# A sixth set of expert weights, in tiles that are idle in the expert stage

## The chip, the cores and the metric

The kernel runs on one core of a Trainium2 chip, as one launch. The metric is the device time of one execution in microseconds (us). A core has five instruction streams that wait for each other by semaphores: PE (TensorE, matrix products), DVE (VectorE), ACT (ScalarE), POOL (GpSimd) and SP (SyncE, which here issues most of the DMA transfers). Transfers are carried out by 16 DMA engines that all queues share.

## The reference: what is computed

One inference step of a two-layer decoder for 256 prompt rows and 32 sample rows (288 tokens, model width 1024), in float32. Each layer is a mixer, then a mixture of experts, both with RMS norm ahead and residual added behind:

```
layer 0 mixer:  z = gelu(h @ w_in); u, v = halves(z); v = rms_norm(v, g_v)
                out = (u * (causal w_s mix of v over 128-row chunks + b_s)) @ w_out
layer 1 mixer:  q, k, v = h @ w_qkv; q, k normed and rotated
                block-sparse attention (blocks of 256, top 3 past blocks + own),
                past keys and values of the sample rows from a paged cache; out @ w_o
both layers:    group = argmax softmax(x @ w_group); 2 best of the 4 experts in it
                y = sum over the 2 experts e of gate_e * (silu(x @ w_gate[e]) * (x @ w_up[e])) @ w_down[e]
```

There are 16 experts per layer. One expert has gate and up weights of 1024 x 256 and down weights of 256 x 1024, that is 3 x 1.049 MB, so a layer's experts are 50 MB that have to be read in full.

## The kernel before, in words

The program is written by hand, engine by engine; the order of instructions on an engine is the order of the code, and semaphores (`S`, `E[l]`, some named apart) tie them together.

**Order of the stages.** Layer 0: input projection to z (weights in `half_a`, then `half_b`), mixing, output projection (`project(0)`, weights `a_w_out` in `half_a`), routing, expert stage, then layer 1: qkv projection, attention with paged keys and values, output projection (`project(KT)`, weights `b_w_o` in `half_b`), routing, expert stage, outputs.

**The expert stage.** Tokens are put into slots, 64 to an expert. Work items q = 0 to 14 are the first 64 tokens of experts 0 to 14; a loop with a count known only at run time (`n_more`, at least 1) does expert 15 and what overflowed. For each item PE runs `gate_up` (L1488, 32 matmuls), `gated_up` of the item before (L1499), a table for the indices three items ahead (L1441), the turning of the gathered rows of the next item (`rows_up`, L1470, 4 transposes) and `down` of the item before (L1510, 8 matmuls). POOL gathers an item's token rows from `h_rows` in HBM two items ahead (L563) and scatters results (L568). `h_rows` itself is written by ACT's queue (L707) after routing's norm, and `h_out` counts its landings.

**The weight buffers.** Five sets are used in turn: item q takes set q mod 5 of `e1, p0, e0, p1, own`. `e0`/`e1` are `ew_in`/`ew_down`; `p0`/`p1` lie in `half_a`/`half_b`; `own` lies in `sq`, `hT` and `tokbuf`, which are free only once logits and `h_rows` are done. SP issues all the loads, one load of 1.049 MB each for gate, up and down. Four sets are loaded ahead of the stage: items 0, 2 and 3 during layer 0's z projections and item 1 (in `half_a`) once the output projection has let go of it; in layer 1 items 1, 2 and 0 as attention frees `half_a` and the `ew` tiles, and item 3 (in `half_b`) after the output projection. `own` comes after `logits` and `h_out`. From then on the load of item q waits for `gate_up` (semaphore `gu`, q - 4) and, for the down part, for `down` (`dn`) of item q - 5, whose buffer it takes (`expert`, L431 to L439). The loop always uses `e1`; its first load waits for 11 items (`holds`).

Around this: in the start `ident_in` and `gains_in` count loads that PE waits for together (L1557, L1558); `chunk_out` and `rows_out` count output writes.

Of the kernel before, what the change touches and what calls it, by code (L numbers as in the profile page):

```python
# [12 lines left out]
P = 128  # L13
# [11 lines left out]
HALF = 512  # L25
# [28 lines left out]
def hybrid_step(nc, t, o):  # L54
    D = t["x_prompt"].shape[2]
    TP = t["x_prompt"].shape[1]
    NB, TS = t["x_sample"].shape[0:2]
    TSA = NB * TS
# [26 lines left out]
    with ExitStack() as ctx:  # L85
# [3 lines left out]
        def sem(name):  # L89
            return ctx.enter_context(nc.semaphore(name))  # L90
# [34 lines left out]
        def landed(home, part, turn):  # L125
# [148 lines left out]
        names = """dispatch h_out ident_in x_row xr_t xr_sb x_in w_v_in const_in small_in gains_in pages_in w_u_in w_out_in  # L274
            fill prep prep_sb xt squared meansq rooted normed
            z z_sb vtok vtok_sb mixed gated proj res chunk_out
# [16 lines left out]
        s_own, s_own_down = sem("s_own"), sem("s_own_down")  # L293


        BUFS = 5

        def weights_of(l, q):

            kind, turns = ("e1", "p0", "e0", "p1", "own")[q % BUFS], q // BUFS + 1  # L300
            over = l * (LAST // BUFS) + turns
            if kind == "own":
                return last_in, last_down, s_own, 32 * over, s_own_down, 16 * over
            u = int(kind[1])
            if kind[0] == "e":
                return [ew_in[u][:, f] for f in range(2)], ew_down[u], E[l][f"w{u}"], 32 * turns, E[l][f"wd{u}"], 16 * turns
            return [pre_in[u][:, f] for f in range(2)], pre_down[u], s_pre[u], 32 * over, s_pre_down[u], 16 * over
# [78 lines left out]
        def _(sp):  # L386
            def load(dst, src, s):
                sp.dma_start(dst, src).then_inc(s, 16)  # L388
# [8 lines left out]
            load(ident, t["consts"][:, cols["ident"]], S["ident_in"])  # L397
# [32 lines left out]

            def expert(l, q, wait):  # L431

                w_in, w_down, s_in, _, s_down, _ = weights_of(l, q)
                if wait:
                    sp.wait_ge(E[l]["gu"], q - BUFS + 1)
                expert_in(l, q, w_in, s_in)
                if wait:
                    sp.wait_ge(E[l]["dn"], q - BUFS + 1)
                expert_down(l, q, w_down, s_down)  # L439

            def expert_own(l):

                w_in, w_down, s_in, _, s_down, _ = weights_of(l, BUFS - 1)
                sp.wait_ge(S["logits"], l + 1)
                sp.wait_ge(S["h_out"], 16 * NT * (l + 1))
                expert_in(l, BUFS - 1, w_in, s_in)
                sp.wait_ge(E[l]["xt"], 1)
                expert_down(l, BUFS - 1, w_down, s_down)
# [24 lines left out]
            expert(0, 0, False)  # L473
            expert(0, 2, False)
# [4 lines left out]
            expert(0, 3, False)  # L479

            sp.wait_ge(S["vtok_sb"], 2 * NT)
            sp.dma_start(o["chunk"].rearrange("l b t d -> (l b t) d"), tokbuf[0:TSA, CH, :]).then_inc(S["chunk_out"], 16)
            sp.wait_ge(S["proj"], KT)
            expert(0, 1, False)
# [34 lines left out]
            sp.wait_ge(S["pv"], 6)  # L519
            expert(1, 1, False)  # L520
            sp.wait_ge(S["pv"], 7)
            expert(1, 2, False)
            sp.wait_ge(S["pv"], 8)
            expert(1, 0, False)
            sp.wait_ge(S["proj"], 2 * KT)
            expert(1, 3, False)
# [7 lines left out]
            sp.wait_ge(S["rows_out"], 64)  # L534
            sp.wait_ge(S["chunk_out"], 16)
# [114 lines left out]
        def _(act):  # L650
# [138 lines left out]
            act.wait_ge(S["chunk_out"], 16)  # L789
# [45 lines left out]
            act.wait_ge(S["chunk_out"], 16)  # L835
# [34 lines left out]
            act.wait_ge(S["rows_out"], 64)  # L870
# [473 lines left out]
        def _(pe):  # L1344
# [84 lines left out]
            def experts(l):  # L1429
# [50 lines left out]
                def gate_up(q, w_in, s, landed_in, free):  # L1480

                    u = u_of(q)
                    pe.wait_ge(s, landed_in)
                    pe.wait_ge(el["xt_sb"], q + 1)
                    upto(pe, el["hid"], free)
                    for k in range(KT):
                        for f in range(2):
                            mm = pe.matmul(PS[f * SLOT:(f + 1) * SLOT, 2 + u, 0:EF], x_slotsT[:, u, k % 4, k // 4, :],  # L1488
                                           w_in[f][:, k, :], start=(k == 0), stop=(k == KT - 1))
                    mm.then_inc(el["gu"], 1)  # L1490
# [11 lines left out]
                def down(q, w_down, s, landed_down, free):  # L1502

                    u = u_of(q)
                    pe.wait_ge(s, landed_down)
                    pe.wait_ge(el["ht_sb"], q + 1)
                    upto(pe, el["y_sb"], free)
                    for f in range(FB):
                        for half in range(2):
                            mm = pe.matmul(PS[half * SLOT:(half + 1) * SLOT, 5 + u, :], hidT[:, f, :],  # L1510
                                           w_down[:, f, half * HALF:(half + 1) * HALF], start=(f == 0), stop=(f == FB - 1))
                    mm.then_inc(el["dn"], 1)
# [36 lines left out]
                with pe.Fori(0, more) as i:  # L1549
                    q = i + LAST  # L1550
                    gate_up(q, [ew_in[1][:, f] for f in range(2)], el["w1"], 32 * i + 32 * (LAST // BUFS + 1), q)
                    table_of(q + 2)
                    gated_up(q)
                    down(q, ew_down[1], el["wd1"], 16 * i + 16 * (LAST // BUFS + 1), q)
                    rows_up(q + 1, 16 * i + gathered(LAST + 2)[1], q + 1)

            pe.wait_ge(S["ident_in"], 16)  # L1557
            pe.wait_ge(S["gains_in"], 16 * 5)  # L1558
# [283 lines left out]
def constants(TP, NB, TS, past):  # L1842
# [40 lines left out]
    c[:, cols["holds"]] = np.where(np.arange(11) == 0, 11, 15 + np.arange(11))  # L1883
# [38 lines left out]
```

## Time and profile before

| | us |
|---|---|
| median of 3 runs | 702.25 (701.89 to 703.86) |
| profiled execution, its own time | 700.85 |
| its span | 699.1 |
| PE busy in the span | 613.1 (88%) |
| DVE, ACT, POOL busy | 274.7 (39%), 143.6 (21%), 117.3 (17%) |
| HBM read, written | 178.45 MB, 13.50 MB (275 GB/s over the span) |

The table is of the whole span. What decides about a change of buffers is seen only in stages: in the timeline, "[2.41 <-DMA x]" behind a row says that the engine stood idle 2.41 us ahead of it and that the transfer x ended the wait. "PEclk" is the granted TensorE clock as a share of 2.4 GHz; matmuls at the lower of its two levels, 1.2 GHz, take about twice as long. "GB/s" is what the DMA engines moved.

### The profile page before, as it was taken

To read this page: it belongs to the slowest core of one execution; us is meant where nothing else is said; L and a number is where in the kernel's file an instruction comes from. 1 tells how busy PE (TensorE), PEld (TensorE's weight loads), DVE (VectorE), ACT (ScalarE), POOL (GpSimd) and SP (SyncE) were. 2 spreads that over 40 slices of the span, in tenths; PEclk is the share of its full clock that TensorE was granted. 3 is DMA by queue.
4 is the path that set the end of the run, shared out by engine and by line. 5 is a ranking of instruction groups with operands and counts; after the bars stand their busy time and mean duration, and the time that the engine had idled before them with its cause. 6 is when DMAs were issued, how large, how long until landed. Compare 5 with 4: busy or idle time off the path is not lost. (4 is left out here: it accounts for less than half of the span.)

```text
span 699.1 us, 11201 instructions
## 1 busy us (share of the span) xinstructions
PE 613.1 (88%) x4061; PEld 407.3 (58%) x4061; DVE 274.7 (39%) x829; ACT 143.6 (21%) x322; POOL 117.3 (17%) x175
## 2 busy tenths in 40 slices
PE   3999999978999988599999996985997899998850
PEld 1777787745555544476666674564773556554420
DVE  2221231144633422535775777340014463342224
ACT  4012101152111111312111554321015211111100
POOL 0000000001233221004322411230000123232210
PEclk9999999989999998789999999998898999999985
DMA  8995104068799993699423666589926879999535
GB/s 340 287 360 201 41 0 188 0 249 324 314 411 410 412 410 140 257 387 368 146 69 121 221 218 234 181 312 389 412 93 250 316 287 412 412 411 413 233 129 203
DMA packets 60820, 184.59 MB, mean 264 GB/s; under 512 B 12142, under 2 KB 12832, under 8 KB 56542
## 3 DMA queue, kind: packets, MB, share of 16 engines
q1 hardware_dynamic: 49022, 153.17, 57.3%
q0 software_dynamic: 10400, 26.00, 10.0%
q10 hardware_dynamic: 1344, 4.72, 1.8%
q8 instruction: 32, 0.52, 0.3%
q14 instruction: 22, 0.18, 0.1%
HBM read 178.45 MB, written 13.50 MB: 275 GB/s over the span
## 5 line engine op out<-in xcount | busy, mean ns | idle before, releaser
L1362 PE MATMUL PS<-hT,half_b 128*128 128x288 f32 x384 | 101.9, 422 | 6.7 <-DMA half_b<-in_b_w_o 6.7
L1362 PEld LDWEIGHTS PS<-hT,half_b 128*128 128x128 f32 x384 | 74.4, 198 | 29.1 <-issue 7.8
L563 POOL DMA_INDIRECT zT<-h_rows,where x33 | 34.2, 1036 | 244.9 <-DMA h_rows<-tokbuf 136.4
L1362 PE MATMUL PS<-hT,half_a 128*128 128x288 f32 x256 | 69.0, 425 | 0.0
L568 POOL DMA_INDIRECT y_rows<-zT,where x33 | 33.5, 1015 | 158.8 <-ACT zT L739 153.7
L1488 PE MATMUL PS<-ew_in,zT 128*64 128x256 f32 x480 | 57.7, 396 | 2.6 <-DMA ew_in<-in_moe_w_up 1.9
L1362 PEld LDWEIGHTS PS<-hT,half_a 128*128 128x128 f32 x256 | 49.0, 196 | 17.8 <-DVE zT L1208 2.8
L1062 DVE COPY zT<-PS 128x128 f32<-128x128 f32 x33 | 9.6, 292 | 112.3 <-PE PS L1499 106.7
L1488 PEld LDWEIGHTS PS<-ew_in,zT 128*64 128x64 f32 x480 | 37.6, 143 | 25.0 <-issue 11.0
L739 ACT COPY zT<-PS 128x512 f32<-128x512 f32 x33 | 19.3, 586 | 100.7 <-PE PS L1510 100.7
L992 DVE TENSOR_SCALAR zT<-lanes,slots 128x128 bf16<-128x128 bf16 (+1 forms) x222 | 39.0, 247 | 1.8 <-DVE slots L1095 1.3
L732 ACT ACTIVATE zT<-PS 64x256 f32<-64x256 f32 x33 | 12.5, 377 | 117.1 <-PE PS L1488 117.1
L892 DVE TENSOR_TENSOR xT<-PS,xT 128x288 f32<-128x288 f32 x16 | 7.3, 458 | 68.3 <-PE PS L1362 68.3
L1510 PE MATMUL PS<-ew_down,zT 128*64 128x512 f32 x120 | 32.4, 664 | 1.3 <-issue 1.3
L1050 DVE TENSOR_TENSOR zT<-PS,gains_rows 128x512 f32<-128x512 f32 x35 | 24.2, 692 | 19.8 <-PE PS L1470 18.9
L1362 PE MATMUL PS<-zT,half_a 128*128 128x288 f32 x128 | 31.8, 407 | 0.0
L1470 PE MATMUL PS<-cst,zT 128*128 128x128 f32 x140 | 27.1, 318 | 0.9 <-ACT zT L744 0.7
L1362 PEld LDWEIGHTS PS<-zT,half_a 128*128 128x128 f32 x128 | 24.0, 190 | 6.3
L1488 PE MATMUL PS<-sq,zT 128*64 128x256 f32 x96 | 23.5, 400 | 2.5 <-DMA hT<-in_moe_w_up 2.4
L1488 PE MATMUL PS<-half_b,zT 128*64 128x256 f32 x192 | 23.5, 401 | 1.9 <-DMA half_b<-in_moe_w_up 1.9
L1470 PEld LDWEIGHTS PS<-cst,zT 128*128 128x128 f32 x140 | 20.0, 210 | 6.8 <-issue 3.2
L1488 PE MATMUL PS<-hT,zT 128*64 128x256 f32 x96 | 23.4, 400 | 0.0
(314 smaller groups left out, 883.7 us busy)
## 6 DMA issues: line engine op xcount, KB each, us to landing
ew_in<-in_moe_w_gate SPq DMA_DIRECT2D x15, 1024.0 KB, 16.4
ew_in<-in_moe_w_up SPq DMA_DIRECT2D x15, 1024.0 KB, 18.0
ew_down<-in_moe_w_down SPq DMA_DIRECT2D x15, 1024.0 KB, 16.5
half_b<-in_moe_w_gate SPq DMA_DIRECT2D x6, 1024.0 KB, 12.8
half_b<-in_moe_w_up SPq DMA_DIRECT2D x6, 1024.0 KB, 15.6
half_b<-in_moe_w_down SPq DMA_DIRECT2D x6, 1024.0 KB, 12.2
half_a<-in_moe_w_gate SPq DMA_DIRECT2D x6, 1024.0 KB, 12.1
half_a<-in_moe_w_up SPq DMA_DIRECT2D x6, 1024.0 KB, 13.1
```

The lines of the kernel that those rows point to most:

```text
L563: pool.indirect_dma_start(out=x_slots[:, u, :], out_offset=None, in_=h_dram.rearrange("t (h n) -> (t h) n", h=2), in_offset=bass.IndirectO ...
L568: pool.indirect_dma_start(out=y_dram[l].rearrange("t k (h n) -> (t k h) n", h=2), out_offset=bass.IndirectOffsetOnAxis(ap=where[:, r, 1:2] ...
L732: act.activation(silu, PS[0:SLOT, 2 + u_of(q), 0:EF], ACT.Silu).then_inc(el["silued"], 1)
L739: act.copy(y_slots[:, u, :], PS[:, 5 + u, :]).then_inc(el["y_sb"], 1)
L892: dve.tensor_tensor(xT[:, ob, :], PS[:, 4 + ob % 3, 0:T], xT[:, ob, :], ALU.add).then_inc(S["res"], 1)
L992: last = dve.tensor_scalar(hot_of(q)[0:m, c, k, :], lanes[0:m, :], slots[0:m, c, k:k + 1], -float(SLOT * q) if isinstance(q, int) else 0.0 ...
L1050: dve.tensor_tensor(x_slotsT[:, u].rearrange("p j h n -> p (j h) n"), PS[:, u, :].rearrange("p (m n) -> p m n", n=SLOT), gains_rows[:, l, ...
L1062: dve.tensor_copy(hidT, PS[:, 4, 0:FB * SLOT].rearrange("p (f n) -> p f n", f=FB)).then_inc(el["ht_sb"], 1)
L1362: mm = pe.matmul(PS[:, bank, 0:T], w[:, k, col:col + P], src[:, k, :], start=(k == 0), stop=(k == KT - 1))
L1470: mm = pe.transpose(PS[:, u, j * P:(j + 1) * P], x_slots[:, u, bass.ds(j, P, 4)], ident)
L1488: mm = pe.matmul(PS[f * SLOT:(f + 1) * SLOT, 2 + u, 0:EF], x_slotsT[:, u, k % 4, k // 4, :], w_in[f][:, k, :], start=(k == 0), stop=(k == ...
L1510: mm = pe.matmul(PS[half * SLOT:(half + 1) * SLOT, 5 + u, :], hidT[:, f, :], w_down[:, f, half * HALF:(half + 1) * HALF], start=(f == 0), ...
```

## The change

A sixth set, `idle`, is added. Its gate part takes `xT`, its up part `shared` (6 of the 8 row blocks) and `probT` (2), its down part `ws_both` and the last 1024 columns of `half_b`. The order of the sets is `e0, p1, p0, e1, idle, own`, so `idle` serves items 4 and 10 and `own` items 5 and 11, and the load of item q waits for `gate_up` and `down` of item q - 6. Items 0 to 3 are loaded at the places where four items were loaded before, but in layer 0 item 2 and in layer 1 item 1 is now the one that comes after the output projection. Item 4's up and down are loaded ahead of the stage: in layer 0 after the gating (`gated`), in layer 1 after attention's last transposes (`ot`), with the second half of down after the projection. Its gate part is loaded after `logits`, ahead of `own`. `holds` starts at 10. `ident_in` is merged into `gains_in`, `chunk_out` into `rows_out`.

```diff
-        BUFS = 5
+        BUFS = 6
+        KINDS = ("e0", "p1", "p0", "e1", "idle", "own")
+        idle_in = [[(0, KT, xT_flat[:, 0:KT * EF])],
+                   [(0, 4, shared[:, 0:4 * EF]), (4, 6, shared[:, 4 * EF:6 * EF]), (6, KT, probT_flat[:, 0:2 * EF])]]
+        idle_down = [ws_flat[:, 0:D], half_b[:, n_item + D:n_item + 2 * D]]
...
-            kind, turns = ("e1", "p0", "e0", "p1", "own")[q % BUFS], q // BUFS + 1
-            over = l * (LAST // BUFS) + turns
+            kind, turns = KINDS[at], q // BUFS + 1
+            over = l * len(range(at, LAST, BUFS)) + turns
+            if kind == "idle":
+                return w_in, w_down, s_idle, 64 * over, s_idle_down, 32 * over
...
-            load(ident, t["consts"][:, cols["ident"]], S["ident_in"])
+            load(ident, t["consts"][:, cols["ident"]], S["gains_in"])
...
+            def idle_gate(l, e):
+                load(idle_in[0][0][2].rearrange("p (h n) -> p h n", h=2),
+                     t["moe_w_gate"][l, e].rearrange("(h p j) n -> p h (j n)", h=2, p=P), s_idle)
+            def idle_up(l, e):
+                rows = t["moe_w_up"][l, e].rearrange("(h p j) n -> p h (j n)", h=2, p=P)
+                for k0, k1, x in idle_in[1]:
+                    load(x, rows[:, k0 // 4, (k0 % 4) * EF:(k0 % 4 + k1 - k0) * EF], s_idle)
+            def idle_down_rows(l, e, which=range(FB)):
+                rows = t["moe_w_down"][l, e].rearrange("(p k) n -> p k n", p=P)
+                for f in which:
+                    load(idle_down[f], rows[:, f, :], s_idle_down)
...
             def experts(l):
+                sp.wait_ge(S["logits"], l + 1)
+                idle_gate(l, IDLE)
                 expert_own(l)
...
-                    free = sp.value_load(holds[0:1, bass.ds(i, 1)], min_val=11, max_val=N_MAX - 1)
+                    free = sp.value_load(holds[0:1, bass.ds(i, 1)], min_val=LAST - BUFS + 1, max_val=N_MAX - 1)
...
             expert(0, 0, False)
-            expert(0, 2, False)
+            expert(0, 3, False)
...
-            expert(0, 3, False)
+            expert(0, 1, False)
...
+            sp.wait_ge(S["gated"], KT)
+            idle_up(0, IDLE)
+            idle_down_rows(0, IDLE)
             sp.wait_ge(S["proj"], KT)
-            expert(0, 1, False)
+            expert(0, 2, False)
             experts(0)
...
             sp.wait_ge(S["pv"], 6)
-            expert(1, 1, False)
-            sp.wait_ge(S["pv"], 7)
             expert(1, 2, False)
-            sp.wait_ge(S["pv"], 8)
+            sp.wait_ge(S["pv"], 7)
             expert(1, 0, False)
-            sp.wait_ge(S["proj"], 2 * KT)
+            sp.wait_ge(S["pv"], 8)
             expert(1, 3, False)
+            sp.wait_ge(S["ot"], NG)
+            idle_up(1, IDLE)
+            idle_down_rows(1, IDLE, (0,))
+            sp.wait_ge(S["proj"], 2 * KT)
+            idle_down_rows(1, IDLE, (1,))
+            expert(1, 1, False)
             experts(1)
...
-    c[:, cols["holds"]] = np.where(np.arange(11) == 0, 11, 15 + np.arange(11))
+    c[:, cols["holds"]] = np.where(np.arange(11) == 0, 10, 15 + np.arange(11))
```

On PE only the operands of `gate_up` and `down` change (`w_in(f, k)` and `w_down(f)` return slices of the set's tiles).

SP's queue between layer 0's output projection and its expert stage, before: the row with `half_a` gate is item 1, `sq` is item 4 (`own`), `ew_in` is item 5.

```order
L482 DMA out_chunk<-tokbuf 32x1024
L388 DMA half_a<-in_moe_w_gate 128x2x1024
L388 DMA half_a<-in_moe_w_up 128x2x1024
L388 DMA half_a<-in_moe_w_down 128x2048
L388 DMA sq<-in_moe_w_gate 128x2x1024
L388 DMA hT<-in_moe_w_up 128x2x1024
L388 DMA tokbuf<-in_moe_w_down 128x2048
L388 DMA ew_in<-in_moe_w_gate 128x2x1024
```

The same place now: `half_a` is item 2, `shared`, `probT`, `ws_both`, `half_b` and `xT` are item 4, `sq` is item 5, `ew_in` is item 6.

```order
L544 DMA out_chunk<-tokbuf 32x1024
L418 DMA shared<-in_moe_w_up 128x1024
L418 DMA shared<-in_moe_w_up 128x512
L418 DMA probT<-in_moe_w_up 128x512
L418 DMA ws_both<-in_moe_w_down 128x1024
L418 DMA half_b<-in_moe_w_down 128x1024
L418 DMA half_a<-in_moe_w_gate 128x2x1024
L418 DMA half_a<-in_moe_w_up 128x2x1024
L418 DMA half_a<-in_moe_w_down 128x2048
L418 DMA xT<-in_moe_w_gate 128x2x1024
L418 DMA sq<-in_moe_w_gate 128x2x1024
L418 DMA ew_in<-in_moe_w_gate 128x2x1024
```

Five loads of item 4 have come in ahead of `half_a`, its gate stands ahead of `sq`, and the first load that waits for an expert to finish is that of item 6 and no longer that of item 5 (the up and down rows of `sq`'s item, between the last two, are left out).

SP's queue ahead of layer 1's stage, before: `ew_in` and `ew_down` are item 0, `half_b` item 3, `sq` item 4.

```order
L388 DMA ew_in<-in_moe_w_gate 128x2x1024
L388 DMA ew_in<-in_moe_w_up 128x2x1024
L388 DMA ew_down<-in_moe_w_down 128x2048
L388 DMA half_b<-in_moe_w_gate 128x2x1024
L388 DMA half_b<-in_moe_w_up 128x2x1024
L388 DMA half_b<-in_moe_w_down 128x2048
L388 DMA sq<-in_moe_w_gate 128x2x1024
```

The same place now: `ew_in` and `ew_down` are item 3, the five rows after them and `xT` item 4, the `half_b` rows with 2x1024 and 2048 columns item 1, `sq` item 5.

```order
L418 DMA ew_down<-in_moe_w_down 128x2048
L418 DMA shared<-in_moe_w_up 128x1024
L418 DMA shared<-in_moe_w_up 128x512
L418 DMA probT<-in_moe_w_up 128x512
L418 DMA ws_both<-in_moe_w_down 128x1024
L418 DMA half_b<-in_moe_w_down 128x1024
L418 DMA half_b<-in_moe_w_gate 128x2x1024
L418 DMA half_b<-in_moe_w_up 128x2x1024
L418 DMA half_b<-in_moe_w_down 128x2048
L418 DMA xT<-in_moe_w_gate 128x2x1024
L418 DMA sq<-in_moe_w_gate 128x2x1024
```

After the output projection there are now one load of 0.52 MB and one of 1.05 MB more ahead of `sq`, and the item that comes last is item 1.

## Rows read from the trace of the kernel before

**Rows 1.** Who PE waited for: us in total, times, longest us; expert weights only.
```profile
PE PS L1488 <- DMA hT<-in_moe_w_up: 2.4, 1, 2.4
PE PS L1488 <- DMA half_b<-in_moe_w_up: 1.9, 1, 1.9
PE PS L1488 <- DMA ew_in<-in_moe_w_up: 1.9, 1, 1.9
```

**Rows 2.** Timeline of PE, layer 0's expert stage: start us, us, engine, line, operation.
```profile
170.23 3.67 PE L1488 MATMUL PS<-half_a,zT 128*64 128x256 f32 x32 [0.88 <-DVE zT L1050]
...
250.72 3.62 PE L1488 MATMUL PS<-half_b,zT 128*64 128x256 f32 x32
254.28 0.45 PE L1499 MATMUL PS<-cst,zT 64*128 64x64 f32 x2
...
260.00 0.69 PE L1488 MATMUL PS<-sq,zT 128*64 128x256 f32 x1 [2.41 <-DMA hT<-in_moe_w_up]
...
265.25 0.45 PE L1499 MATMUL PS<-cst,zT 64*128 64x64 f32 x2
...
276.69 3.39 PE L1510 MATMUL PS<-ew_down,zT 128*64 128x512 f32 x8 [0.43 <-issue]
```

**Rows 3.** Timeline of PE, layer 1's expert stage.
```profile
620.22 0.75 PE L1470 MATMUL PS<-cst,zT 128*128 128x128 f32 x4
...
629.37 3.62 PE L1488 MATMUL PS<-ew_in,zT 128*64 128x256 f32 x32
632.92 0.45 PE L1499 MATMUL PS<-cst,zT 64*128 64x64 f32 x2
...
638.20 5.36 PE L1488 MATMUL PS<-half_b,zT 128*64 128x256 f32 x32 [1.95 <-DMA half_b<-in_moe_w_up]
643.49 0.45 PE L1499 MATMUL PS<-cst,zT 64*128 64x64 f32 x2
...
650.53 0.45 PE L1499 MATMUL PS<-cst,zT 64*128 64x64 f32 x2
...
667.91 3.67 PE L1488 MATMUL PS<-ew_in,zT 128*64 128x256 f32 x32 [1.92 <-DMA ew_in<-in_moe_w_up]
```

**Rows 4.** Windows: stretch, us, busy us of engines, PEclk, DMA share, GB/s.
```profile
120.00:140.00 20.00, 20.00 (x96) 15.19 (x95) 2.29 (x5) 2.06 (x6) 0.00 (x0) 1.00 0.00 0
175.00:180.00 5.00, 5.00 (x39) 2.73 (x39) 3.44 (x15) 0.59 (x1) 1.09 (x2) 1.00 0.31 104
185.00:255.00 70.00, 70.00 (x551) 41.17 (x547) 27.85 (x116) 10.01 (x21) 22.53 (x22) 1.00 1.02 411
566.00:650.00 84.00, 81.78 (x620) 47.26 (x620) 32.81 (x135) 11.36 (x24) 23.63 (x24) 0.98 1.02 408
```

**Rows 5.** Timeline of SP's DMA issues ahead of the two expert stages.
```profile
141.79 0.38 SPq L388 DMA_DIRECT2D half_a<-in_moe_w_gate  x1
...
157.12 0.37 SPq L388 DMA_DIRECT2D sq<-in_moe_w_gate  x1
...
526.12 0.37 SPq L388 DMA_DIRECT2D half_b<-in_moe_w_gate  x1
```

**Rows 6.** Timeline: ACT's first write of h_rows in layer 0.
```profile
147.26 0.35 ACTq L707 DMA_DIRECT2D h_rows<-tokbuf  x1
```

**Rows 7.** Timeline of POOL: gathers of token rows.
```profile
157.93 1.21 POOL L563 DMA_INDIRECT zT<-h_rows,where  x1 [136.43 <-DMA h_rows<-tokbuf]
...
542.40 1.10 POOL L563 DMA_INDIRECT zT<-h_rows,where  x1 [71.77 <-DVE where L1004]
...
612.67 1.03 POOL L563 DMA_INDIRECT zT<-h_rows,where  x1 [0.30 <-issue]
```

**Rows 8.** Timeline of PE: where the first gathered rows are turned, layers 0 and 1.
```profile
168.60 0.75 PE L1470 MATMUL PS<-cst,zT 128*128 128x128 f32 x4
...
553.74 0.75 PE L1470 MATMUL PS<-cst,zT 128*128 128x128 f32 x4
```

**Rows 9.** The tile h_rows: from issue to landing of what reads or writes it.
```profile
DMA to landing us min/median/max: 2.1/6.7/7.5
```

More of the change, by code:

```diff
@@ new lines, in hybrid_step, with tiles_of_kind, w_in @@
+        ws_flat = ws_both[:, :, :].rearrange("p a n -> p (a n)")
+        idle_in = [[(0, KT, xT_flat[:, 0:KT * EF])],
+                   [(0, 4, shared[:, 0:4 * EF]), (4, 6, shared[:, 4 * EF:6 * EF]), (6, KT, probT_flat[:, 0:2 * EF])]]
+        idle_down = [ws_flat[:, 0:D], half_b[:, n_item + D:n_item + 2 * D]]
+        def tiles_of_kind(kind):
+            if kind == "idle":
+                def w_in(f, k):
+                    for k0, k1, x in idle_in[f]:
+                        if k0 <= k < k1:
+                            return x[:, (k - k0) * EF:(k - k0 + 1) * EF]
+                return w_in, lambda f: idle_down[f]
+            if kind == "own":
+                pieces, down = last_in, last_down
+            else:
+                u = int(kind[1])
+                whole_in, down = (ew_in[u], ew_down[u]) if kind[0] == "e" else (pre_in[u], pre_down[u])
+                pieces = [whole_in[:, f] for f in range(2)]
+            return lambda f, k: pieces[f][:, k, :], lambda f: down[:, f, :]
@@ L304, in weights_of @@
             u = int(kind[1])
             if kind[0] == "e":
-                return [ew_in[u][:, f] for f in range(2)], ew_down[u], E[l][f"w{u}"], 32 * turns, E[l][f"wd{u}"], 16 * turns
-            return [pre_in[u][:, f] for f in range(2)], pre_down[u], s_pre[u], 32 * over, s_pre_down[u], 16 * over
+                return w_in, w_down, E[l][f"w{u}"], 32 * turns, E[l][f"wd{u}"], 16 * turns
+            return w_in, w_down, s_pre[u], 32 * over, s_pre_down[u], 16 * over
         LAST = NE - 1
@@ L431, in expert @@
+            def idle_down_rows(l, e, which=range(FB)):
+                rows = t["moe_w_down"][l, e].rearrange("(p k) n -> p k n", p=P)
+                for f in which:
+                    load(idle_down[f], rows[:, f, :], s_idle_down)
             def expert(l, q, wait):
-                w_in, w_down, s_in, _, s_down, _ = weights_of(l, q)
+                _, _, s_in, _, s_down, _ = weights_of(l, q)
+                kind = KINDS[q % BUFS]
                 if wait:
                     sp.wait_ge(E[l]["gu"], q - BUFS + 1)
-                expert_in(l, q, w_in, s_in)
+                if kind == "idle":
+                    idle_gate(l, q)
+                    idle_up(l, q)
+                elif kind == "own":
+                    expert_in(l, q, last_in, s_in)
+                else:
+                    u = int(kind[1])
+                    expert_in(l, q, [(ew_in if kind[0] == "e" else pre_in)[u][:, f] for f in range(2)], s_in)
@@ L437, in expert @@
                 if wait:
                     sp.wait_ge(E[l]["dn"], q - BUFS + 1)
-                expert_down(l, q, w_down, s_down)
+                if kind == "idle":
+                    idle_down_rows(l, q)
+                elif kind == "own":
+                    expert_down(l, q, last_down, s_down)
+                else:
+                    expert_down(l, q, (ew_down if kind[0] == "e" else pre_down)[u], s_down)
+            IDLE = KINDS.index("idle")
             def expert_own(l):
-                w_in, w_down, s_in, _, s_down, _ = weights_of(l, BUFS - 1)
+                q = KINDS.index("own")
+                _, _, s_in, _, s_down, _ = weights_of(l, q)
@@ L869, in _ @@
             root_rows(1)
-            act.wait_ge(S["rows_out"], 64)
+            act.wait_ge(S["rows_out"], 80)
             scaled_rows(1)
@@ L1550, in experts @@
                     q = i + LAST
[L1551 removed]
+                    gate_up(q, tiles_of_kind("e1")[0], el["w1"], 32 * i + 32 * (LAST // BUFS + 1), q)
                     table_of(q + 2)
                     gated_up(q)
[L1554 removed]
+                    down(q, tiles_of_kind("e1")[1], el["wd1"], 16 * i + 16 * (LAST // BUFS + 1), q)
                     rows_up(q + 1, 16 * i + gathered(LAST + 2)[1], q + 1)
[L1557 to L1558 removed]
+            pe.wait_ge(S["gains_in"], 16 * 6)
             pe.transpose(PS[:, 6, 0:5 * KT + 2], gain_rows[:, :], ident[0:5 * KT + 2, 0:5 * KT + 2]).then_inc(S["prep"], 1)
```

35 lines of the change are left out of this document (20 added, 15 removed).

## The prediction

> **What bounds the kernel now.** I read three views in this order: PE's waits, PE's timeline through the two expert stages, and the windows of the same stages. PE is busy for 88% of the span, so a gain has to come from places where it stands still or is slow. Its waits for expert weights are only three [rows 1]: 2.4, 1.9 and 1.9 us. The reader is to see in the timeline where they lie.
>
> In layer 0, PE does one item after another at a fixed pace: item 1's gate_up starts at 170.23 and item 13's at 250.72 [rows 2], so (250.72 - 170.23) / 12 = 6.71 us an item, and none of them waits for weights. Item 14 does: it was due at 257.43 and started at 260.00, because the up part of its load had not landed. After the wait its first matmul takes 0.69 us; the granted clock has fallen to its lower level, 1.2 GHz, and the item's gate_up lasts 265.25 - 260.00 = 5.25 us where item 13's lasted 254.28 - 250.72 = 3.56. In layer 1 item 12 starts on time at 629.37, and item 13 waits [rows 3].
>
> The windows say why the last items are late and not the first. From 185 to 255 the DMA engines move 411 GB/s with a busy share of 1.02, and 408 from 566 to 650 [rows 4]: they are full. An item's 3 x 1.049 MB of weights alone take 3.146 / 0.411 = 7.65 us there, more than PE's 6.71. The weights fall behind by about a microsecond an item, plus what gathers and scatters take, and the sets loaded beforehand are used up just before the end. Yet at 175 to 180 the engines move only 104 GB/s, and from 120 to 140 nothing [rows 4]: early loads wait for free buffers, not for the engines.
>
> **The change part by part.** *The sixth set.* The load of item 5 used to wait for item 0's gate_up and down; now that of item 6 waits for the same events. PE's early pace is unchanged, so from the first such wait on, the queue carries at the same times the same number of bytes, one item further on. Item 14 then lands when item 13 did, and item 13 when item 12 did. The bytes for that, 3.146 MB a layer, come into the idle time ahead of the stage (item 4's up and down) and into the gap after `logits` (its gate, and `own` behind it).
>
> Layer 0: item 13 started without a wait, so its place in the queue had landed by 250.72; item 14 is due at 257.43, 6.7 us later. Layer 1: item 13's place landed at 638.20 [rows 3]; item 14 is due at 629.37 + 2 x 6.71 = 642.79, 4.6 us later. Both waits go. The gain is what the ends of item 14's gate_up move by:
> layer 0: 265.25 - (257.43 + 3.56) = 4.26 us, of which 2.57 is lateness and 1.69 the lower clock;
> layer 1: 650.53 - (642.79 + 632.92 - 629.37) = 650.53 - 646.34 = 4.19 us, of which 638.20 - 636.08 = 2.12 is item 13's lateness, (643.49 - 638.20) - 3.55 = 1.74 its slow clock, and 0.33 lateness of item 14 itself.
> What is late next in layer 1 is the loop: its second turn waits 1.92 us for `ew_in` [rows 3]. That load waits for the first turn's gate_up, with one buffer whatever the number of sets, so the 1.92 stays. The first turn's load moves one place forward with the rest, and PE reaches it about 4.2 us earlier; an item takes 7.65 us of the queue, so it keeps a margin.
>
> *What is moved ahead of own.* This is the price of the plan. The gate load of item 4 is issued after logits, before ACT writes `h_rows` at 147.26 [rows 6]. In this trace those writes come behind the 3.146 MB issued at 141.79, and `own`, which waits for them, is issued at 157.12 [rows 5]. If the engines serve in order of issue, 1.049 MB more costs 1.049 / 0.411 = 2.55 us there, and in layer 1, with half of down as well, 1.573 / 0.411 = 3.83 us. The first gather of POOL is queued behind that wait. It is issued at 157.93 and 542.40 [rows 7], and PE turns its rows at 168.60 and 553.74 [rows 8], 10.67 and 11.34 us later; a gather lands in at most 7.5 [rows 9]. Margins of 3.2 and 3.8 us cover the delays, the second only just (there the gather waited last for an index, so not all of the delay reaches it). I take 0. With the cover gone, all of 2.55 + 3.83 = 6.4 us would be lost. Below zero nothing can come of it, since it only adds bytes.
>
> The Trainium skill's page "DMA: Bandwidth & Descriptors" (Queues, rings and completion order) says that each DMA engine takes turns between the queue rows that have work. By it the writes of ACT's queue would share with SP's backlog and the delay would be under 2.55 us; here, 9.9 us from first write to `own`, it looks like waiting in line, and by either the sum stays the same.
>
> *The item that comes last.* In layer 0 it is now item 2, a pace later than item 1 was. In layer 1 it is item 1 with half of item 4's down ahead of it, 3.67 MB from 526.12 [rows 5], 8.9 us at 411 GB/s, with 27.6 us until item 1's rows are even turned at 553.74. Cost 0. Item 4's other parts (2.1 MB, 5.1 us) are issued in layer 0 into the stretch with no traffic at all; cost 0, and 0 too if they took twice as long.
>
> *Smaller pieces.* An `idle` set takes six loads, with rows of 2 and 4 KB for 4 and 8. At 0.37 us an issue [rows 5] three more cost SP 1.1 us of its 6.71. No row of before shows such rows inside an expert stage: between 0 and, if its 1.57 MB that are cut finer ran at half rate, 3.8 us of queue time for item 10, against margins of 4.6 and more. I take 0.
>
> *Merged signals.* PE's two waits at the start and SP's two at the end end with the later one, as before; under 0.1 us in all, taken as 0. PE's matmuls keep number and shape.
>
> Sum: -(4.26 + 4.19) = -8.45 us. Against the profiled execution's own 700.85 (span 699.1 and 1.75 around it) this is 692.4; that execution lies 1.4 below the median of the runs, so the same step from 702.25 gives **693.8 us**.
>
> **The rivals.**
>
> *Waits go, slow clock stays (697.2).* The 1.69 + 1.74 = 3.43 us of slow matmuls might come back somewhere: all that follows begins earlier, and stretches at 1.2 GHz occur in the loop as well, where one down takes 3.39 us [rows 2]. Then only 8.45 - 3.43 = 5.02 us are won. For it: that down stands behind a wait of only 0.43 us. Against it: with no waits, the items from 185 to 255 had a granted clock of 1.00 throughout [rows 4].
>
> *Slow stretches lessen elsewhere too (690.4).* The mirror of it: two stretches of about 1.7 us each in the loops or in attention fall where PE waits anyway; -8.45 - 3.4 = -11.9.
>
> *The change doesn't do what it says (702.3).* If the queue, not the buffers, already sets item 14's arrival from the start, delayed `own` eats what was loaded ahead, and item 14 lands as before. Against it speaks the window at 175 to 180 with 104 GB/s: there is room in the queue.
>
> *The first gather becomes late (700.2).* 693.8 + 6.4, when both delays reach PE whole.
>
> *All gathers become late (slower, 713.8).* One mechanism: gathers run on the same engines as the weights. They have little margin: the one issued at 612.67 was turned at 620.22 [rows 3, 7], 7.55 us later, and rows that land 7.5 us after issue [rows 9] just make it; that transposition was due one pace after the one before and came 0.2 late. If a deeper weight queue makes each of items 5 to 14 in both layers 1 us late, 20 x 1.0 - 8.45 = +11.5. It decides from 8.45 / 20 = 0.42 us an item. Against it: the queue was full for 70 us in layer 0 [rows 4] and the median landing was still 6.7 us [rows 9], and by the argument above the backlog at a given time is the same, only one item on.
>
> The same page of the Trainium skill (same section) says that a semaphore's increment lands only after every earlier write of that DMA engine, across its queues. That is this rival's mechanism: gathers would signal behind the weights. The trace agrees only in so far as landings are 6.7 us with the queue full; no run here shows them grow with the backlog.
>
> **How the numbers follow.** Forecast 0.70 (its own range 692.1 to 695.5, one slow stretch of 1.7 us more or less); waits only 0.12; slow stretches lessen too 0.06; no effect 0.04; first gather late 0.03; all gathers late 0.05. About 0.3%, 2.1 us, is what a measurement of this kernel can tell from no change. Faster: 0.70 + 0.12 + 0.06 = 0.88. Within 0.3%: 0.04 + 0.03 = 0.07. Slower: 0.05. The range of 8 in 10 takes in the forecast's range, the waits-only case with a microsecond of spread upward and a part of the case below: 691.0 to 698.4; it leaves out about 0.15.
>
> **What would show it.** Right: items 1 to 14 of both stages at an even 6.71 us in PE's timeline, none of PE's waits for the weights of items 13 and 14, item 14's gate_up of 3.6 us; `own` issued 2 to 4 us later than before after the routing; the wait of 1.9 us for `ew_in` in the second turn of layer 1's loop still there. Wrong: a wait for `xT`, `shared` or `half_a` on L1556; a wait at the first turned rows (the cover of the first gather gone); transposes of gathered rows that start late again and again (all gathers); or an even stage with slow matmuls in the loops, which would be the first rival.

## The result, and the profile after

The changed kernel takes 690.43 us (median of 4 runs, 689.0 to 691.56) and the kernel before, in 4 runs beside it, 702.07: ratio 0.984, 95% interval [0.981, 0.986]. The forecast was 693.8 with a range of 691.0 to 698.4. The sign and the mechanism are as forecast; the time lies 3.4 us under the forecast and 0.6 under the range. Measured twice more, with more runs, the change gives 0.988 [0.985, 0.991] and 0.988 [0.986, 0.990], some 8.2 us by the ratio. All 15 runs of the changed kernel have a median of 691.75 and a mean of 691.88, all 62 of the kernel before 701.35 and 701.25, 9.4 to 9.6 us apart, with 0.9 to either side from their scatter (twice the error of the difference of the means, standard deviations 1.32 and 2.34). So 8.45 is not far off, the first measurement is the largest of three, and the question is what came on top.

The profiled execution after took 691.56 (span 689.9), to be set against 700.85 (span 699.1). PE's waits for expert weights first: line, waited for, us in total, times, longest.

```profile
PE PS L1556 <- DMA ew_in<-in_moe_w_up: 2.5, 1, 2.5
```

Of the three waits for expert weights [rows 1] one is left, that of the loop's second turn, as forecast.

PE's timeline of the changed kernel in layer 0 (start us, us, engine, line, operation); L1556, L1567 and L1578 are what L1488, L1499 and L1510 were:

```profile
171.84 3.67 PE L1556 MATMUL PS<-half_b,zT 128*64 128x256 f32 x32 [0.88 <-DVE zT L1118]
...
252.33 3.62 PE L1556 MATMUL PS<-half_b,zT 128*64 128x256 f32 x32
255.89 0.45 PE L1567 MATMUL PS<-cst,zT 64*128 64x64 f32 x2
...
259.04 3.62 PE L1556 MATMUL PS<-half_a,zT 128*64 128x256 f32 x32
262.59 0.45 PE L1567 MATMUL PS<-cst,zT 64*128 64x64 f32 x2
...
274.03 1.94 PE L1578 MATMUL PS<-ew_down,zT 128*64 128x512 f32 x8 [0.43 <-issue]
```

Item 1 starts at 171.84, item 13 at 252.33: (252.33 - 171.84) / 12 = 6.71 us an item as before, and item 14 follows at 259.04, one pace later, with 3.55 us in place of 5.25. From the start of item 1 to the end of item 14's gate_up it is 90.75 us against 265.25 - 170.23 = 95.02 [rows 2]: 4.27 us less, where 4.26 was forecast.

The same in layer 1, from item 12 on:

```profile
625.03 3.62 PE L1556 MATMUL PS<-ew_in,zT 128*64 128x256 f32 x32
...
631.73 3.62 PE L1556 MATMUL PS<-half_b,zT 128*64 128x256 f32 x32
...
638.43 3.62 PE L1556 MATMUL PS<-half_a,zT 128*64 128x256 f32 x32
641.99 0.45 PE L1567 MATMUL PS<-cst,zT 64*128 64x64 f32 x2
...
659.57 6.24 PE L1556 MATMUL PS<-ew_in,zT 128*64 128x256 f32 x32 [2.48 <-DMA ew_in<-in_moe_w_up]
668.05 3.57 PE L1578 MATMUL PS<-ew_down,zT 128*64 128x512 f32 x8 [0.43 <-issue]
671.54 0.75 PE L1538 MATMUL PS<-cst,zT 128*128 128x128 f32 x4
```

From item 12 to the end of item 14's gate_up it is 16.96 us against 650.53 - 629.37 = 21.16 [rows 3]: 4.20 less, where 4.19 was forecast. But the loop's second turn now runs its whole gate_up at the lower clock: 6.24 us where it was 3.67.

The windows after (stretch, us, busy us of engines, PEclk, DMA share, GB/s), for the stretches that answer to [rows 4]:

```profile
120.00:140.00 20.00, 20.00 (x95) 15.23 (x94) 2.29 (x5) 2.05 (x6) 0.00 (x0) 1.00 0.12 48
176.00:181.00 5.00, 5.00 (x42) 2.90 (x40) 4.02 (x16) 0.59 (x1) 0.79 (x1) 1.00 0.22 61
186.00:256.00 70.00, 70.00 (x549) 41.07 (x546) 28.13 (x117) 9.72 (x21) 22.20 (x22) 1.00 1.03 410
561.00:642.00 81.00, 80.70 (x629) 47.16 (x625) 32.80 (x135) 11.54 (x24) 24.07 (x24) 1.00 1.01 403
```

The queue is as full as before in both stages, 410 and 403 GB/s. What has changed is that 48 GB/s move ahead of the stage where nothing moved, that early in the stage 61 move where 104 did, and that the granted clock in layer 1's stage is 1.00 and no longer 0.98.

SP's issue of item 4's gate and the two of `own` after:

```profile
145.84 0.37 SPq L418 DMA_DIRECT2D xT<-in_moe_w_gate  x1
...
159.37 0.37 SPq L418 DMA_DIRECT2D sq<-in_moe_w_gate  x1
...
539.12 0.37 SPq L418 DMA_DIRECT2D sq<-in_moe_w_gate  x1
```

ACT's first writes of `h_rows` now stand at 148.13 and 527.28:

```profile
148.13 0.35 ACTq L775 DMA_DIRECT2D h_rows<-tokbuf  x1
...
527.28 0.33 ACTq L775 DMA_DIRECT2D h_rows<-tokbuf  x1
```

In layer 0 `own` comes 11.24 us after the first write, before 157.12 - 147.26 = 9.86 [rows 5, 6]: 1.4 us later. In layer 1 it comes 11.84 us after it, before 540.63 - 531.60 = 9.03, so 2.8 us later; the two rows of the kernel before:

```profile
531.60 0.33 ACTq L707 DMA_DIRECT2D h_rows<-tokbuf  x1
...
540.63 0.37 SPq L388 DMA_DIRECT2D sq<-in_moe_w_gate  x1
```

PE at the first gathered rows, layers 0 and 1:

```profile
170.22 0.75 PE L1538 MATMUL PS<-cst,zT 128*128 128x128 f32 x4
...
549.25 0.75 PE L1538 MATMUL PS<-cst,zT 128*128 128x128 f32 x4
```

Neither row has a wait in front of it, as in [rows 8]: the cover of the first gather held. Its rows are:

```profile
160.17 1.21 POOL L631 DMA_INDIRECT zT<-h_rows,where  x1 [138.77 <-DMA h_rows<-tokbuf]
...
539.85 1.10 POOL L631 DMA_INDIRECT zT<-h_rows,where  x1 [73.60 <-DMA h_rows<-tokbuf]
```

The 10.67 and 11.34 us from issue to use [rows 7, 8] have shrunk to 10.05 and 9.40. In layer 1 it is now the write of `h_rows` and no longer an index that the gather waits for last. Landings of the tile have a median of 6.9 us, before 6.7 [rows 9]; the longest took 9.3, before 7.5.

**Where the 9.2 us of the two spans went.** At item 1 of layer 0 the profile after is 171.84 - 170.23 = 1.61 us behind. Layer 0's items win 4.27. Its loop wins another 1.45: the down that took 3.39 [rows 2] takes 1.94. Between the loop and item 12 of layer 1 0.23 are won, then the items win 4.20. Layer 1's loop gives 1.46 back (its last row ended at 679.37 before and ends at 672.29). That is 7.08 us at PE's last matmul; behind it, in the few microseconds in which the results are read back and added, another 2.12 come. The 1.61 at the start are not the change: item 1 starts between 170.2 and 172.7 in seven traces with five sets and between 170.4 and 172.0 in seven with six. For the last 2.12 the prediction has no term.

That place, in the profile before: SP issues the three loads of `y_rows`, and DVE makes its first sum of 128 rows.

```profile
682.58 1.52 SPq L388 DMA_DIRECT2D tokbuf<-y_rows  x3
...
691.21 1.23 DVE L1339 TENSOR_TENSOR tokbuf<-tokbuf,zT 128x1024 f32<-128x1024 f32 x1 [2.54 <-DMA tokbuf<-y_rows]
```

And after:

```profile
675.83 1.29 SPq L418 DMA_DIRECT2D tokbuf<-y_rows  x3
...
681.93 1.23 DVE L1407 TENSOR_TENSOR tokbuf<-tokbuf,zT 128x1024 f32<-128x1024 f32 x1 [0.30 <-DMA zT<-y_rows]
```

From issue to sum it is 8.63 us before and 6.10 after, with the same transfers. Call this the tail.

### The profile page after: what moved, and what is told of

Its sections match the earlier page's. It is cut to its first block and busy times, and to the rows that moved or that the text cites. A ratio compares the mean times of both kernels' runs of the same rounds, so it can differ in the third digit from the quotient of the medians.

```text
span 689.9 us, 11212 instructions
## 1 busy us (share of the span) xinstructions
PE 613.2 (89%) x4061; PEld 409.1 (59%) x4061; DVE 274.6 (40%) x829; ACT 143.4 (21%) x322; POOL 117.0 (17%) x175
## 5 line engine op out<-in xcount | busy, mean ns | idle before, releaser
L1556 PE MATMUL PS<-ew_in,zT 128*64 128x256 f32 x416 | 53.2, 414 | 3.2 <-DMA ew_in<-in_moe_w_up 2.5
L1556 PEld LDWEIGHTS PS<-ew_in,zT 128*64 128x64 f32 x416 | 34.6, 150 | 23.5 <-issue 11.5
L1578 PE MATMUL PS<-ew_down,zT 128*64 128x512 f32 x104 | 27.5, 651 | 1.3 <-issue 1.3
L1556 PE MATMUL PS<-half_b,zT 128*64 128x256 f32 x192 | 21.8, 380 | 1.7 <-DVE zT L1118 1.7
L1281 DVE RECIPROCAL rec<-std 128x288 f32<-128x288 f32 x12 | 23.3, 1942 | 0.0
L848 ACT ACTIVATE zT<-PS 128x288 f32<-128x288 f32 x16 | 6.6, 410 | 78.0 <-PE PS L1430 78.0
```

What stands on the lines that cost most here:

```text
L1281: dve.reciprocal(rec[:, h % 2, :], std[:, h % 2, :]).then_inc(S["hrec"], 1)
```

## The experiments

Twelve more measurements on three chips, each with runs of the kernel before beside it.

**Both kernels again.** No edit.

> The changed kernel, once more, unchanged. Theory 'waits' (what is won is the waits for the weights of items 13 and 14 with the slow clock behind them, 8.1 to 8.5 us by both traces, and the other 3 us of the first measurement are chance of low-clock stretches and of the last loads): 8 to 10 us faster than the kernel before, ratio 0.986 to 0.989. Rival 'more than the waits' (something else in the change brings 3 us every time): 11 to 12.5 us faster, ratio 0.982 to 0.984. In its trace both expect items 1 to 14 at an even 6.71 us an item in both stages.

> The kernel before once more, for a second trace of it. All theories: 700 to 704 us; the waits of 2.4 us at item 14 of layer 0 and of about 2 us at item 13 of layer 1 are there again. Theory 'waits': stretches at the lower clock outside those two places, and the time of the last loads of y_rows, differ from the first trace by 1 to 3 us.

> The changed kernel, unchanged, timed once more beside the others of this call. The first measurement gave 11.6 us, the second 8.6 (medians). Theory 'waits' (8.1 to 8.5 us from the waits of items 13 and 14, the rest chance): 7 to 10 us faster, ratio 0.986 to 0.990. Theory 'waits and tail' (besides these, the last loads of y_rows go through 1.2 us sooner every time, since the traces of the five-set kernels show a gap in them and the two of the six-set kernel don't): 9 to 10.5 us. Rival 'more than the waits': 11 to 12.5. In the trace the waits theory leaves the last loads open (6 to 8.6 us from their issue to the first 128-row sum); 'waits and tail' wants 6.0 to 6.2.

The changed kernel takes 692.96 and 691.59 us, where the kernel before takes 701.55 and 700.68: ratios 0.9884 and 0.9881, a smaller gain than the first 0.9838. So part of the first result's 11.6 us was the scatter of its 4 runs a side. One run of the kernel before by itself gave 700.76. The tail is 6.81 us in it, and 6.03 and 5.98 in the changed kernel.

**Order and signals alone.** All of the change except the sixth set:

```diff
-        BUFS = 6
-        KINDS = ("e0", "p1", "p0", "e1", "idle", "own")
+        BUFS = 5
+        KINDS = ("e1", "p1", "p0", "e0", "own")
```

with the loads of item 4 (`idle_gate`, `idle_up`, `idle_down_rows`) left out and `holds` at 11.

> All of the change but the sixth set: five sets in the order e1, p1, p0, e0, own, the new order of items ahead of the stage (item 2 last in layer 0, item 1 in layer 1), the merged signals, the operands by slices. Theory 'waits': no difference, within 1 us of the kernel before, the waits of items 13 and 14 still there. Rival 'more than the waits': 2 to 4 us faster, from the order or the signals.

702.58 us, ratio 1.001 [0.999, 1.004]. PE's waits in it:

```profile
PE PS L1546 <- DMA hT<-in_moe_w_up: 4.6, 2, 2.4
PE PS L1546 <- DMA ew_in<-in_moe_w_up: 3.1, 2, 1.8
```

The late items are back, and so is the wait of the loop; order and merged signals are worth nothing that these runs can tell, as forecast. The tail is 7.49 us: they don't shorten it either.

**The waits alone, first try.** The kernel before; item 13's three loads take 16 of 128 partitions, so that the queue has room for item 14 (the rest of the tile keeps the weights of expert 8, so the results are not the reference's).

```diff
+                rows = slice(0, 16 if isinstance(e, int) and e == 13 else P)
-                    load(dst[f].rearrange("p (h j) n -> p h (j n)", h=2), ...
+                    load(dst[f].rearrange("p (h j) n -> p h (j n)", h=2)[rows], ...
```

> The kernel before with five sets, but of expert 13's weights only 16 of 128 partitions are loaded in each layer (0.39 MB instead of 3.15 MB; the rest of the tile keeps expert 8's weights, so this expert's results are not the reference's). Nothing else of the change. It takes away the waits of items 13 and 14 without a sixth set. Theory 'waits': it wins what the waits are worth, 8.45 us by the sum, ratio 0.987 to 0.989, and the same as after_again within 1 us. Rival 'more than the waits': it wins 8.45, and after_again wins 3 us more than it.

703.52 us, ratio 1.003 [1.001, 1.005]: slower. The waits for weights at items 13 and 14 are gone, but gathers are late in their place. PE's timeline, layers 0 and 1:

```profile
255.00 1.03 PE L1472 MATMUL PS<-cst,zT 128*128 128x128 f32 x4 [4.21 <-DMA zT<-h_rows,where]
...
639.87 0.75 PE L1472 MATMUL PS<-cst,zT 128*128 128x128 f32 x4 [3.49 <-DMA zT<-h_rows,where]
```

The window of 12 us in which these loads are carried out, and SP's longest issue in it, here and in the kernel before:

```profile
242.00:254.00 12.00, 8.32 (x68) 4.59 (x64) 3.45 (x13) 1.34 (x3) 3.06 (x3) 1.00 1.03 192
```

```profile
246.11 5.10 SPq L388 DMA_DIRECT2D ew_down<-in_moe_w_down  x1
```

```profile
247.04 3.94 SPq L388 DMA_DIRECT2D ew_down<-in_moe_w_down  x1
```

192 GB/s at a busy share of 1.03, where the kernel before moves 409 at the same share in the same window. Of the 192 x 12 = 2.30 MB only 0.39 are item 13's; had the other 1.91 gone at 409 GB/s, in 4.7 us, item 13's would have taken the remaining 7.3, about as long as its whole load at 409 (3.146 / 0.409 = 7.7; an estimate). An SP issue is long with a full queue in the kernel before as well. The experiment says nothing on the waits; it shows what loads on 16 partitions do to the gathers beside them, while the queue of the kernel before, just as full, makes none that late.

**The waits alone, second try.** The kernel before; item 13's loads take an eighth of the columns on all 128 partitions.

```diff
+                part = slice(0, 128 if isinstance(e, int) and e == 13 else 1024)
-                    load(dst[f].rearrange("p (h j) n -> p h (j n)", h=2), ...
+                    load(dst[f].rearrange("p (h j) n -> p h (j n)", h=2)[:, :, part], ...
```

> The kernel before with five sets, but of expert 13's weights only 1/8 of the columns is loaded in each layer, on all 128 partitions (0.39 MB instead of 3.15 MB; the rest of the tile keeps expert 8's weights, so its results are not the reference's). It mends light13, whose loads of 16 partitions brought the full queue down to 143 to 250 GB/s for 12 us and made a gather 4.2 us late. Theory 'waits': without that the waits at items 13 and 14 go and 8.45 us are won, ratio 0.986 to 0.990, the same as the changed kernel within 1.5 us. 'Waits and tail': 1.2 us less than the changed kernel, gap in the last loads still there. Rival: gathers wait again, no gain.

693.01 us, ratio 0.990 [0.988, 0.992]: 6.9 us by the ratio, 7.7 by the medians (700.68 before). PE's timeline in layer 0:

```profile
250.72 3.62 PE L1490 MATMUL PS<-half_b,zT 128*64 128x256 f32 x32
254.27 0.45 PE L1501 MATMUL PS<-cst,zT 64*128 64x64 f32 x2
...
257.42 0.38 PE L1490 MATMUL PS<-sq,zT 128*64 128x256 f32 x1
...
260.97 0.45 PE L1501 MATMUL PS<-cst,zT 64*128 64x64 f32 x2
```

Item 14 starts at 257.42, the very time for which the prediction had it due, and its gate_up takes 3.55 us. The kernel with five sets and no late item stands at the forecast of 693.8 within its runs (691.94 to 696.46). Its tail is 8.21 us. So the late items with their low clock are worth 6.9 us here, with an interval of 5.5 to 8.5 by the ratio's, and the 8.45 lies at its upper end; what the changed kernel has beyond that lies elsewhere. (The edit takes 2.75 MB a layer off the queue, so it is no exact copy of what the sixth set does.)

**The depth without loading ahead.** The changed kernel, with all of item 4 loaded behind `own`:

```diff
             def experts(l):
-                sp.wait_ge(S["logits"], l + 1)
-                idle_gate(l, IDLE)
                 expert_own(l)
+                idle_gate(l, IDLE)
+                idle_up(l, IDLE)
+                idle_down_rows(l, IDLE)
```

> The changed kernel with six sets, but nothing of item 4's weights ahead of the expert stage: its gate, up and down are issued behind own's loads. Theory 'waits' by the queue's order (depth of the buffers decides; there is room for 2.1 MB more in the gap after the first items, and item 14 keeps 1.5 to 3 us of its margin): the same as the changed kernel within 1 us, items 1 to 14 at an even pace. Rival 'preload' (the 2.1 MB a layer that are loaded during the projections are what wins): the queue is 2.1 MB, 5.1 us, longer at its end, item 14 waits 0 to 1 us in layer 0 and 1 us in layer 1 with the clock behind it, 2 to 5 us slower than the changed kernel.

691.69 us, ratio 0.988 [0.986, 0.990], the same as the changed kernel beside it (691.59), with 1.3 us to either side from the scatter of the two. The only wait for expert weights that it has, and SP's first issues of `own` and of item 4:

```profile
PE PS L1550 <- DMA ew_in<-in_moe_w_up: 2.2, 1, 2.2
```

```profile
157.12 0.37 SPq L418 DMA_DIRECT2D sq<-in_moe_w_gate  x1
...
160.99 0.45 SPq L418 DMA_DIRECT2D xT<-in_moe_w_gate  x1
```

What counts is how many sets there are, not that one of them is loaded early. Its `own` is issued when it was before, and the delay that this avoids is worth nothing, as the prediction's 0 for it says.

**Where SP's last issues stand.** The first five traces with five sets have tails of 8.63, 6.81, 7.49, 6.33 and 8.21 us and SP rows (its three issues) of 1.52 or 1.53 us, the first five with six sets 5.96 to 6.10 and 1.28 or 1.29. Two edits to the kernel before that leave its work as it is: 24 increments of an unused semaphore on SP in a stretch in which it waits, and the first loads of gains cut into 15 in place of 5.

```diff
+            for _ in range(24):
+                sp.sem_inc(S["held"], 1)
             expert(0, 0, False)
```

> The kernel before, with 24 increments of an otherwise unused semaphore on SP in a stretch where SP waits, ahead of expert 0's loads: every later instruction of SP stands 24 places further on. It tells apart two reasons for the last loads of y_rows, which took 6.3 to 8.6 us from SP's issue to the first sum of 128 rows in five runs with five sets, and 5.96 to 6.1 us in five runs with six. Theory A (where these three issues stand in SP's instruction stream): the tail falls to about 6.0 us, with issues of 1.28 us in place of 1.52, and the time to about 700 us. Theory B (the number of transfers issued before, or what these did): the tail stays at 6.3 to 8.6 with issues of 1.52 us, and the time stays within 0.3% of the kernel before.

> The kernel before, with the loads of the two layers' first and second gains cut into 8 and 4 pieces: 10 transfers more on SP, all in the first microseconds, nothing else changed. Theory A (the place of the three last issues in SP's stream, or the number of transfers ahead of them, which the sixth set raises by 12): the tail of the last loads may fall to about 6.0 us. Theory B (what the sixth set itself does): the tail stays at 6.3 to 8.6 us. Theory C (chance): as B, and the six-set runs of this call show tails over 6.3 too. By A the time falls by some 1.5 us less what the start pays for 10 issues (about 0.5 us each at most, 5 us, if they lie on the way of the first transposes); by B and C it stays or rises by that.

> The changed kernel, with the same 24 increments on SP ahead of expert 0's loads. Theory A (place in SP's instruction stream): the tail may grow from 6.0 us to 7 or 8.5, with issues of 1.52 us, and the time by 1.5 us to some 693. Theory B (what the sixth set does) and theory C (the number of transfers): the tail stays at 6.0 us, the time at 690 to 692.

The tail of the two is 6.00 and 5.67 us, from SP's row to the sum; the first of them:

```profile
685.47 1.29 SPq L388 DMA_DIRECT2D tokbuf<-y_rows  x3
```

```profile
691.47 1.23 DVE L1341 TENSOR_TENSOR tokbuf<-tokbuf,zT 128x1024 f32<-128x1024 f32 x1
```

So five sets can have the short tail without any new buffer, and with no more transfers than before, as theory A has it. What goes with it stands in the table of DMA queues, restricted to the tail (queue, kind: packets, MB, share). Before, 682.5 to 691.2:

```profile
q10 hardware_dynamic: 332, 1.17, 39.5%
q1 hardware_dynamic: 361, 1.24, 37.9%
q14 instruction: 1, 0.01, 0.4%
```

With the 24 increments, 685.4 to 691.4:

```profile
q1 hardware_dynamic: 255, 0.91, 49.6%
q10 hardware_dynamic: 228, 0.80, 34.3%
```

After, 675.8 to 681.9:

```profile
q1 hardware_dynamic: 256, 0.92, 47.2%
q10 hardware_dynamic: 231, 0.82, 35.0%
```

In the kernel before one packet of instructions is fetched (q14, 0.01 MB) among the last loads; in the others none. It is not gone: each of these kernels fetches 22 such packets. With the 24 increments the one from the tail comes some 50 us ahead of these loads, at 630 to 640, where the kernel before has none:

```profile
q14 instruction: 1, 0.01, 0.2%
```

In the changed kernel, whose stream on SP is longer too, it comes at 620 to 626, where again the kernel before has none. So the place in SP's stream decides when this fetch comes. The tie to the tail holds for all fourteen traces: the five with a fetch there have tails of 6.33 to 8.63 us and SP rows of 1.52 or 1.53, the nine without have 5.67 to 6.10 and 1.28 or 1.29. The Trainium skill's page "Runtime: NRT & Kernel Launch" (Instruction fetch mechanics) says that a sequencer fetches its next block by a DMA queue of its own while it runs on, and that crossing a block is mostly hidden. Where the fetch falls among the last loads these traces don't agree: the means of the tail are 7.49 and 5.95, 1.5 us at the end of the kernel. How one fetch holds up the loads around it no run shows.

The times say less than the traces: 700.16, ratio 0.997 [0.994, 1.000] and 700.61, ratio 1.000 [0.997, 1.003]; 1.5 us are 0.998, and both intervals hold it. What the second pays for ten more issues at its start no run separates. The changed kernel with the 24 increments takes 691.17, ratio 0.985 [0.980, 0.989], and keeps its tail of 5.94: the fetch did not come back, so these 24 places don't bring a fetch back in among the last loads.

**The low clock in the loop.** The changed kernel, with idle products on PE in the loop:

```diff
                     table_of(q + 2)
+                    idle_products(2, 4)
                     gated_up(q)
...
                     rows_up(q + 1, 16 * i + gathered(LAST + 2)[1], q + 1)
+                    idle_products(4, 4)
```

> The changed kernel with matmuls on constants in PE's waits of the run-time loop: 2 of 288 columns behind the index table, 4 at the end of a turn (about 0.5 us each at full clock, into a bank that is written anew afterwards). Aim: the second turn of layer 1 ran at the lower clock in both traces of the changed kernel (its gate_up 6.24 us instead of 3.65). Theory 'clock': the loop's gate_up and down run at full clock, 3 to 5 us faster than the changed kernel. Rival 'waits set the loop': the wait for ew_in (2.5 to 3.1 us) and the scatters set the loop's time, and the inserted matmuls add to it: 0 to 2 us slower.

> The changed kernel with the idle products in the loop over the extra items once more, to see whether its 2 us hold: ratio to the kernel before 0.983 to 0.987 and below that of the changed kernel by 0.001 to 0.003. The rival, that the 2 us were the scatter of runs: 0.988, as the changed kernel had in its last two measurements. Tail 6.0 us by every theory.

689.41 us, ratio 0.985 [0.983, 0.987], and 690.90, ratio 0.985 [0.981, 0.988]. PE's timeline of the second, in layer 1's loop:

```profile
653.23 1.94 PE L1578 MATMUL PS<-ew_down,zT 128*64 128x512 f32 x8 [0.43 <-issue]
...
659.34 3.67 PE L1556 MATMUL PS<-ew_in,zT 128*64 128x256 f32 x32 [1.13 <-DMA ew_in<-in_moe_w_up]
...
667.11 1.94 PE L1578 MATMUL PS<-ew_down,zT 128*64 128x512 f32 x8 [0.43 <-issue]
```

What took 6.24 and 3.57 us takes 3.67 and 1.94, all at the higher clock; in the first of the two traces the last down still took 3.68. The 11 runs have a mean of 690.68, the 15 of the changed kernel 691.88: 1.2 us less, with an interval of 0 to 2.4 from their scatter (standard deviations 1.70 and 1.32). The 3 to 5 us that were expected of the clock did not come, and the changed kernel with the 24 increments, measured beside the second of the two, has 0.985 too. It has the lowest mean of the study, but these runs do not settle that it is faster.

## Why the prediction was right, and where it was wrong

- *The sixth set, -4.26 and -4.19.* Right in mechanism and size: -4.27 and -4.20 in the trace after, and 6.9 us by the ratio for the same waits taken away by other means (light loads for item 13).
- *No part of it from the order or the signals; 0 for smaller pieces and for the item that comes last.* Right: 1.001 for order and signals alone, and items 1 to 14 at an even 6.71 in layer 0 and 6.73 in layer 1, where 0.3 us of waiting for a gather comes in between.
- *What is moved ahead of own, 0, with 2.55 and 3.83 us of delay under cover.* Right in the sum; the delays were smaller, 1.4 us in layer 0, and 2.8 in layer 1. The page "DMA: Bandwidth & Descriptors" of the Trainium skill (Queues, rings and completion order) says that a DMA engine takes turns between the queue rows that have work. By that the delay in layer 0 had to be under the 2.55 us of waiting in line; the trace agrees with 1.4.
- *The wait of 1.9 us for ew_in stays.* Right: 2.5. That the clock falls behind it was not forecast: all four traces of the changed kernel and its shifted copy have 6.2 to 6.4 us for that gate_up, where the one with late loading has 3.67 and those with five sets have 3.67 five times and 5.36 twice.
- *Waits go, slow clock stays (697.2).* Fell in the sum, though one half of what it names is there: slow matmuls did come in layer 1's loop and cost 1.46 us net, while layer 0's loop was rid of 1.45 us of them.
- *All gathers late.* Fell: their landings have a median of 6.9 us after 6.7, and PE waited 0.3 us for one of them.
- *Slow stretches lessen too (690.4).* The number comes near, the mechanism doesn't: layer 0's loop won 1.45 us of clock, layer 1's gave 1.46 back.
- *The step that failed is the sum itself.* It ends at item 14's gate_up: "the gain is what the ends of item 14's gate_up move by", and everything behind is taken to move along unchanged. The tail did not. The change adds instructions to SP's stream, and the packet of them that was fetched among the last loads is fetched some 50 us ahead of them: the tail goes from 8.63 to 6.10 us in the two profiles, and by 1.5 on the means of fourteen traces. The sum with it is -9.95, and 701.35 - 9.95 = 691.4 where 691.75 was measured.
- *The range.* Its low end, 691.0, allowed 2.8 us below the forecast, for the clock alone. Two more things pointed down: the tail, and the base: 702.25 was the median of 3 runs, 0.9 above the median of all 62, whose standard deviation is 2.3. And the first 4 runs of the changed kernel lie 1.3 under the median of all 15, which is luck of the runs as far as anything shows. The three, 1.5 + 0.9 + 1.3 = 3.7, account for the 3.4 us by which the first measurement lies under the forecast. With all runs the time is inside the range, by the right mechanism, two microseconds under the forecast.

## What to carry to other kernels

Where an engine keeps an even pace and a full queue loses to it by a little per item, the waits come at the end of the stage, and one set more puts the loads one item ahead; here that took away the one late item of layer 0 and the two of layer 1, and with the due times read from the pace the gain came out to a tenth of a microsecond. Go on with the accounting to the last instruction: a change that adds instructions to a stream also moves the times at which its instructions are fetched, and a row of an instruction queue among the last loads goes with 1.5 us here. The base and the low end of a range have to carry the scatter of the runs, which here was larger than the effect left to explain.

## What the runs showed of the hardware that was not expected

- A fetch of 0.01 MB of instructions on q14 among the last loads goes with a tail that is 1.5 us longer on the mean (five traces against nine); when SP's stream is moved by 24 instructions, the fetch comes some 50 us ahead of them and the tail is 6.00 us.
- Loads on 16 of 128 partitions, with an eighth of the bytes, kept the DMA engines busy (1.03) at 192 GB/s for 12 us, where the kernel before has 409; PE waited up to 4.2 us for gathers, and an SP issue took 5.10 us in place of 3.94. The same bytes cut by columns gave 693.01 us in place of 703.52.
- With six idle products a turn in the loop a gate_up that took 6.22 to 6.42 us in four traces took 3.67 in two, at the higher clock, though PE still waited for weights just before it (1.13 and 1.17 us, 2.29 to 3.12 without); in one of the two the last down was slow all the same.
